# Scale before shift: the first projection of a hybrid encoder starts on half of its modulation, and the other half comes back as a bias

**Profiler page.** One profiled execution on the slowest core, in us unless ns is written; L12 is line 12 of the kernel. 1 busy time (PEld: TensorE's weight loads), 2 busy tenths in 40 slices (PEclk: granted clock), 3 DMA queues, 4 the chain that ended last, 5 costly groups with the idle time before them and its releaser, 6 DMA issues.

```text
span 1661.6 us, 25552 instructions
## 1 busy us (share of the span) xinstructions
PE 1574.3 (95%) x10434; PEld 1325.5 (80%) x10434; DVE 1146.5 (69%) x1256; ACT 958.3 (58%) x1171; POOL 105.4 (6%) x193
## 2 busy tenths in 40 slices
PE   5999889988999998999879999999999999999997
PEld 3999467768999997996847888888888888888885
DVE  2866541575444455446667888888888888888887
ACT  2553423555333445336747777777777777777775
POOL 2211000000000000000011010100201010000021
PEclk9999899998999999999989999999999999999999
DMA  9820886479552558359329999999999999999995
GB/s 316 248 85 2 310 311 207 148 243 244 152 150 92 168 180 299 102 189 361 120 83 323 358 367 385 359 386 363 381 372 365 381 358 385 363 373 363 370 377 193
DMA packets 268789, 450.05 MB, mean 271 GB/s; under 512 B 12772, under 2 KB 125629, under 8 KB 268657
## 3 DMA queue, kind: packets, MB, share of 16 engines
q1 hardware_dynamic: 264312, 433.72, 75.5%
q0 software_dynamic: 3632, 13.11, 2.0%
q10 hardware_dynamic: 720, 1.50, 0.3%
HBM read 423.78 MB, written 24.51 MB: 270 GB/s over the span
## 4 chain that ended last, share of the span: by engine, by line
PE 46%; DVE 2%; DMA 1%; ACT 1%; issue 0%; SPq 0%; DVEq 0%; ACTq 0%
PE bank L427 14%; PE bank L429 14%; PE bank L428 14%; PE bank L2735 1%; DMA slot_rows<-gate_rows_far 1%; DVE w_lo_late L2975 1%; PE bank L2708 1%; PE bank L2669 0%; PE bank L2719 0%; ACT w_hi_late L2827 0%; PE bank L2663 0%; DVE raw L3114 0%; DVE raw L3108 0%; DVE xT L3103 0%; PE bank L2794 0%
## 5 line engine op out<-in xcount | busy, mean ns | idle before, releaser
L2975 DVE TENSOR_TENSOR w_lo_late<-raw,w_hi_late 128x2048 fp32r<-128x2048 f32 x262 | 598.5, 2291 | 102.0 <-ACT w_hi_late L2827 100.2
L2827 ACT ACTIVATE w_hi_late<-raw 128x2048 fp32r<-128x2048 f32 x262 | 502.6, 1918 | 156.1 <-PE bank L429 155.2
L427 PE MATMUL bank<-w_hi_late,hg_hi 128*128 128x512 f32 (+1 forms) x768 | 292.4, 381 | 0.8 <-DVE w_lo_late L2975 0.8
L428 PE MATMUL bank<-w_lo_late,hg_hi 128*128 128x512 f32 (+1 forms) x768 | 289.4, 377 | 0.0
L429 PE MATMUL bank<-w_hi_late,hg_lo 128*128 128x512 f32 (+1 forms) x768 | 289.4, 377 | 0.0
L331 DVE TENSOR_TENSOR w_lo_main<-raw,w_hi_main 128x2048 fp32r<-128x2048 f32 (+1 forms) x50 | 112.4, 2249 | 89.3 <-ACT w_hi_main L323 89.3
L427 PEld LDWEIGHTS bank<-w_hi_late,hg_hi 128*128 128x128 f32 x768 | 144.6, 188 | 29.8 <-DVE w_lo_late L2975 1.2
L429 PEld LDWEIGHTS bank<-w_hi_late,hg_lo 128*128 128x128 f32 x768 | 144.6, 188 | 29.3
L428 PEld LDWEIGHTS bank<-w_lo_late,hg_hi 128*128 128x128 f32 x768 | 144.7, 188 | 28.0
L427 PE MATMUL bank<-w_hi_late,act_hi 128*128 128x512 f32 x352 | 142.1, 404 | 0.7 <-DVE w_lo_late L2975 0.7
L429 PE MATMUL bank<-w_hi_late,act_lo 128*128 128x512 f32 x352 | 139.6, 396 | 0.0
(11 more groups left out here) (528 smaller groups left out, 2758.8 us busy)
## 6 DMA issues: line engine op xcount, KB each, us to landing
raw<-in_moe_w_gate SPq DMA_DIRECT2D x88, 1024.0 KB, 7.3
raw<-in_moe_w_up SPq DMA_DIRECT2D x88, 1024.0 KB, 7.5
raw<-in_moe_w_down SPq DMA_DIRECT2D x88, 1024.0 KB, 6.3
ada_delta<-in_ada_w SPq DMA_DIRECT2D x32, 1024.0 KB, 7.9
raw<-in_gdn_w_in SPq DMA_DIRECT2D x16, 1024.0 KB, 10.2
slot_rows_far<-zero_row SPq DMA_DIRECT2D x1, 12288.0 KB, 38.9
raw<-in_ffn_w_gate SPq DMA_DIRECT2D x22, 512.0 KB, 4.4
raw<-in_ffn_w_up SPq DMA_DIRECT2D x22, 512.0 KB, 5.6
```

The lines of the kernel that those rows point to most:

```text
L427: pe.matmul(out, w_hi, x_hi, start=start, stop=False)
L428: pe.matmul(out, w_hi, x_lo, start=False, stop=False)
L2827: act.activation(k.w_hi[:, m % SPL, :], k.raw[:, k.slot(m), :], ACT.Copy).then_inc(k.hi_ready, 1)
L2975: dve.tensor_tensor(k.w_lo[:, m % SPL, :], k.raw[:, k.slot(m), :], k.w_hi[:, m % SPL, :], ALU.subtract).then_inc(k.raw_split, 1)
```

**Starting point.**

| | us |
|---|---|
| median of 3 runs | 1666.13 (1662.53 to 1666.99) |
| the profiled execution, its own time | 1663.43 |
| its span | 1661.6 |
| PE busy, DVE busy, ACT busy | 1574.3 (95%), 1146.5 (69%), 958.3 (58%) |

**Reference program.**

```python
sc = jax.nn.silu(c)
mod = (sc @ p['ada_w'][l] + p['ada_b'][l])[:, None, :]
sh_m, sc_m, gt_m, sh_f, sc_f, gt_f = jnp.split(mod, 6, axis=-1)
h = _rmsnorm(x, p['pre_mix_g'][l]) * (1 + sc_m) + sh_m
# _gdn_mixer:
proj = h @ w_in            # 1024 x 4096, and 16 gate columns
qkv, z, b_raw, a_raw = ...
xp = jnp.concatenate([conv_ctx, qkv], axis=1)     # causal 4-tap convolution, then SiLU
```

**Change tried.** The slabs of group 0 are loaded with the scale first (`first_block`). `setup_phase` multiplies only the four scale slabs and turns them (`first_pe`, `first_act`, `first_turn`, `first_dve`, part 0); the four shift slabs go into the ring of raw places between w_in slab 0 and slab 1 (`ring_order`), and PE multiplies them during slab 0 of the projection (`beside`). h is now scaled only. The split of w_in slab 0, done in `setup_phase` before, is the first thing ACT does in `conv_phase`, and on DVE it stands after two tiles of h. After slab 0's products comes `shift_sums`: the turn of the shift, then 48 products with the two shift columns as moving operand, against the same weights. From slab 1 on the two columns ride along, so that a product has 322 columns. `finish` copies the two extra columns of each bank to `bias`, waits for that, and adds them as the bias of its activations; for z this needs one activation for each stream. For the gates POOL adds the shift to h32 in 16 operations after slab 0. The ring's places move on by four, and the scratch areas that `delta_phase` lays into the ring are turned with them.

```diff
-    return [every[ADA_GROUP * g + j] for g in ADA_ORDER for j in range(ADA_GROUP)]
+    return [every[ADA_GROUP * g + first_block(g, j)] for g in ADA_ORDER for j in range(ADA_GROUP)]
+
+
+def first_block(g, j):
+
+    return (j + ADA_GROUP // 2) % ADA_GROUP if g == 0 else j
...
+        if n == first["w_in"] + 1:
+            order += [("ada", j) for j in range(ADA_GROUP // 2, ADA_GROUP)]
...
+    def first_pe(self, pe, n):
+
+        part, j = divmod(n, ADA_GROUP // 2)
+        block, half = divmod(first_block(0, n), 2)
+        bank = (self.ps[0], self.ps[7])[part]
+        self.ada_arrived(pe, n)
+        for q in range(KT // 2):
+            last = pe.matmul(bank[32 * q:32 * q + 32, :], self.c_pad[:, half * (KT // 2) + q, C_AT - 2 * block:C_AT - 2 * block + 32],
+                             self.ada_tile(n)[:, q, :], start=(j == 0), stop=(j == ADA_GROUP // 2 - 1))
+        last.then_inc(self.ada_read, 1)
+
+    def first_turn(self, pe, part):
+
+        pe.wait_ge((self.scale_copied, self.ada_copied)[part], 1)
+        bank = (self.ps[0], self.ps[6])[part]
+        for q in range(4):
+            last = pe.matmul(bank[:, 8 * q:8 * q + 8], self.ada_rows[:, q * P:(q + 1) * P], self.ada_sum[:], start=True, stop=True)
+        last.then_inc((self.scale_turned, self.ada_turned)[part], 1)
+
+    def first_act(self, act, part):
+
+        act.wait_ge(self.ada_read, (part + 1) * ADA_GROUP // 2)
+        act.activation(self.ada_rows[:], (self.ps[0], self.ps[7])[part][:], ACT.Copy).then_inc((self.scale_copied, self.ada_copied)[part], 1)
+
+    def first_dve(self, dve, part):
+
+        dve.wait_ge((self.scale_turned, self.ada_turned)[part], 1)
+        bank, blocks = (self.ps[0], self.ps[6])[part], (slice(2, 4), slice(0, 2))[part]
+        tiles = slice(4 * blocks.start, 4 * blocks.stop)
+        mod = self.mod[:, tiles, :].rearrange("p (j q) s -> p q j s", q=4)
+        bias = self.vec_a[:, tiles].rearrange("p (j q) -> p q j", q=4).unsqueeze(3).to_broadcast([P, 4, 2, 2])
+        got = bank[:, 0:32].rearrange("p (q j s) -> p q j s", q=4, j=4)[:, :, blocks, :]
+        return dve.tensor_tensor(mod, got, bias, ALU.add)
...
-            for n in range(ADA_GROUP - 1):
+            for n in range(ADA_GROUP // 2):
                 k.ada_load(sp, n)
-            k.load_through(sp, 0)
-            k.ada_load(sp, ADA_GROUP - 1)
-            k.load_through(sp, 2)
+            k.load_through(sp, 3)
...
-            k.ada_pe(pe, 2)
+            for n in range(2):
+                k.first_pe(pe, n)
...
-            k.ada_pe(pe, 2)
+            for n in range(2, 4):
+                k.first_pe(pe, n)
...
-            k.ada_pe(pe, 4)
-            k.ada_pe(pe, 1)
+            k.first_turn(pe, 0)
...
-            k.ahead_hi(act, 0)
-            k.ada_act(act, 4)
-            k.ada_act(act, 4)
-            k.ada_act(act, 1)
+            k.first_act(act, 0)
...
-            k.ahead_lo(dve, 0)
-            k.ada_dve(dve, 4)
-            k.ada_dve(dve, 1)
+            run(k.first_dve(dve, 0))
...
-            last = k.three(pe, banks[tile % len(banks)][:, 0:T], w_hi[:, q, c], w_lo[:, q, c], x_hi[:, kt, :],
-                           x_lo[:, kt, :], start=(kt == 0), stop=(kt == sum(n_k) - 1))
+            n = width if s or close_first is None else T
+            last = k.three(pe, banks[tile % len(banks)][:, 0:n], w_hi[:, q, c], w_lo[:, q, c], x_hi[:, kt, 0:n],
+                           x_lo[:, kt, 0:n], start=(kt == 0), stop=(kt == sum(n_k) - 1))
...
+        if close_first is not None and s == 0:
+            last = close_first(w_hi, w_lo)
         last.then_inc(k.split_read, 1)
...
+                    pe.wait_ge(shifted, shifted0 + 1)
...
+            def beside(s, step):
+                if s == 0 and step in (KT + 1, KT + 3, KT + 5, KT + 6):
+                    k.first_pe(pe, ADA_GROUP // 2 + (step - KT) // 2)
+                gate_products(s, step)
+
+            def shift_sums(w_hi, w_lo):
+                k.first_turn(pe, 1)
+                pe.wait_ge(shift_lo, shift_lo0 + 1)
+                for half in range(2):
+                    c = slice(half * P, (half + 1) * P)
+                    for kt in range(KT):
+                        last = k.three(pe, k.ps[half][:, T:T + 2], w_hi[:, kt, c], w_lo[:, kt, c], h_hi[:, kt, T:T + 2], h_lo[:, kt, T:T + 2],
+                                       start=(kt == 0), stop=(kt == KT - 1))
+                return last
+
             dense_tiles(k, pe, n0, n_slabs, [KT], h_hi, h_lo, k.ps[0:6], bank_free,
-                        lambda kt: pe.wait_ge(lo_done, lo0 + kt + 1), aside=gate_products)
+                        lambda kt: pe.wait_ge(lo_done, lo0 + kt + 1), aside=beside, width=T + 2, close_first=shift_sums)
 
         def read_before(s):
...
+                for t in (2 * s, 2 * s + 1):
+                    last = act.activation(bias[:, t, :], k.ps[t % 6][:, T:T + 2], ACT.Copy)
+                last.then_inc(bias_ready, 1)
+                act.wait_ge(bias_ready, bias0 + s + 1)
                 for t in (2 * s, 2 * s + 1):
                     bank = k.ps[t % 6]
                     if t < QKV_T:
                         if t >= 4:
                             act.wait_ge(conv_done, t - 3)
                             act.wait_ge(rows_kept, t - 3)
-                        act.activation(xp[:, t % 4, 3:3 + TP], bank[:, 0:TP], ACT.Copy)
-                        act.activation(xp[:, t % 4, TP + 6:T + 6], bank[:, TP:T], ACT.Copy).then_inc(xp_ready, 1)
+                        act.activation(xp[:, t % 4, 3:3 + TP], bank[:, 0:TP], ACT.Identity, bias=bias[:, t, 0:1])
+                        act.activation(xp[:, t % 4, TP + 6:T + 6], bank[:, TP:T], ACT.Identity, bias=bias[:, t, 1:2]).then_inc(xp_ready, 1)
                     else:
-                        act.activation(z_silu[:, t - QKV_T, :], bank[:, 0:T], ACT.Silu).then_inc(z_ready, 1)
-
+                        for part, (c0, n) in enumerate(STREAMS):
+                            last = act.activation(z_silu[:, t - QKV_T, c0:c0 + n], bank[:, c0:c0 + n], ACT.Silu, bias=bias[:, t, part:part + 1])
+                        last.then_inc(z_ready, 1)
+
+            k.ahead_hi(act, n0)
             for kt in range(KT):
                 act.wait_ge(scaled, scaled0 + kt + 1)
-                act.activation(h_hi[:, kt, :], h32[:, kt, :], ACT.Copy).then_inc(hi_done, 1)
-                if kt == KT - 2:
-                    k.ahead_hi(act, n0 + 1)
+                act.activation(h_hi[:, kt, 0:T], h32[:, kt, :], ACT.Copy).then_inc(hi_done, 1)
+            k.first_act(act, 1)
+            act.wait_ge(shift_kept, kept0 + 1)
+            act.activation(h_hi[:, :, T:T + 2], shift, ACT.Copy).then_inc(shift_hi, 1)
             k.ahead_hi(act, n0 + AHEAD - 1)
...
-                        last = dve.tensor_scalar(h32[:, kt, c0:c0 + n], k.x_normed(kt, s), k.coef[:, kt, s:s + 1],
-                                                 shift[:, kt, s:s + 1], ALU.mult, ALU.add)
+                        last = dve.tensor_scalar(h32[:, kt, c0:c0 + n], k.x_normed(kt, s), k.coef[:, kt, s:s + 1], None, ALU.mult)
                     last.then_inc(scaled, 1)
+                if kt == 1:
+                    k.ahead_lo(dve, n0)
                 if kt:
                     dve.wait_ge(hi_done, hi0 + kt)
-                    dve.tensor_tensor(h_lo[:, kt - 1, :], h32[:, kt - 1, :], h_hi[:, kt - 1, :], ALU.subtract).then_inc(lo_done, 1)
+                    dve.tensor_tensor(h_lo[:, kt - 1, 0:T], h32[:, kt - 1, :], h_hi[:, kt - 1, 0:T], ALU.subtract).then_inc(lo_done, 1)
+            k.first_dve(dve, 1).then_inc(shift_kept, 1)
+            dve.wait_ge(shift_hi, shift_hi0 + 1)
+            dve.tensor_tensor(h_lo[:, :, T:T + 2], shift, h_hi[:, :, T:T + 2], ALU.subtract).then_inc(shift_lo, 1)
             k.ahead_lo(dve, n0 + AHEAD - 1)
             for s in range(n_slabs):
                 k.ahead_lo(dve, n0 + s + AHEAD)
...
+
+            for t in range(4):
+                context(t)
+            pool.wait_ge(lo_done, lo0 + KT)
+            pool.wait_ge(shift_kept, kept0 + 1)
+            for kt in range(KT):
+                for s, (c0, n) in enumerate(STREAMS):
+                    last = pool.tensor_scalar(h32[:, kt, c0:c0 + n], h32[:, kt, c0:c0 + n], shift[:, kt, s:s + 1], None, ALU.add)
+            last.then_inc(shifted, 1)
+            for t in range(QKV_T):
+                if t >= 4:
```

25 lines of the change are left out of this document (16 added, 9 removed).

**Outcome.** Slower: a run takes 0.67% more time than it did.

The changed kernel took 1676.73 us in the median (1675.93 to 1680.71, 6 runs) against 1665.55 (6 runs) of the kernel before: ratio 1.0067, 95% interval 1.0050 to 1.0083: slower, clear of the interval, by 0.7%.

The account below looks back on a forecast made before the run. PE was taken to bound the kernel, busy 1574 of 1661.6 us. Slab 1 starting 3.3 us later, 0.66 for wider products and 0.75 at the phase's end sum to 4.7: 1666.1 becomes 1670.8 us, range 1665 to 1678.

Parts of the forecast that it names:

- the forecast's own range: Whole kernel: +2.5 to +7.5 us, 1668.6 to 1673.6, for the main forecast, given a chance of 0.55.
- the rival with the second fall of the clock: Behind slab 0: PE's clock falls again in the wait and two-column products; +11 us, 1677; chance 0.17.
- the ride: Slabs 1 to 15: 720 products of 322 columns instead of 320 cost 0.66 us more.
- Mark 1: First product of the projection: PE starts it at 36.4 instead of 42.2 us, 5.8 us earlier.
- Slab 0: First slab of the projection with four shift slabs: 13.0 us, 4.8 of them at half clock, ending at 49.4.
- The turn and the wait: Behind slab 0: the turn of the shift takes 0.94 us, then PE waits 0.8 us.
- 48 two-column products: Between slab 0 and slab 1: 0.10 us each, 4.8 us in all, bounds 3.3 and 7.1.
- The clock: Behind slab 0: a second fall through the 0.8 us wait and nearly empty products, chance 0.17; against it, PE dense before.
- The end: Behind the phase's last product: copies, a hand-over and four activations take 1.5 us, 0.75 more than before.
- POOL: 16 additions from 50.6 us, free unless one costs over 1.6 us; rival of POOL late: 1680, chance 0.06.
- the slab products are only moved: Up to slab 1: waits removed and waits put in are both 6.8 us; second turn and two-column products are new.

Follow-up runs that it names:

- the second set of runs: The changed kernel timed once more as it is, beside the kernel before; 1684.45 us, ratio 1.0108 to the kernel before.
- e1_wide: Changed kernel with its 48 shift-sum products over 256 columns in place of two; 1674.14 us, ratio 1.0057 to the kernel before.
- d1_no_ride: c1_combo with products of 320 columns from slab 1 on and no bias copies for them; 1670.63 us, ratio 1.0024.
- e4_before48: Kernel before, with 48 two-column products added behind its first slab, into columns nobody reads; 1671.91 us, ratio 1.0039.
- e2_few: Changed kernel with 6 of the 48 two-column products left and slab 1's split put ahead; 1669.87 us, ratio 1.0029.
- c3_shadow: c2_swap with two of four shift slabs multiplied before the first product, six setup loads, second slab's split ahead; 1663.88 us, ratio 1.0003.
- c1_combo: Changed kernel with 256-column shift sums, slab 0's split in the setup, shift slabs earlier and their turn inside slab 0; 1669.04 us, ratio 1.0031.
- c2_swap: c1_combo with the sums turned round: two shift columns stationary, 256 weight columns moving, 24 products for 48; 1670.35 us, ratio 1.0025.

**Why the prediction held in part.**

The time, 1676.7 us, lies inside the range (1665 to 1678) and on the side named likeliest, but outside the forecast's own range (1668.6 to 1673.6): what came true is the rival with the second fall of the clock, given 0.17. The price put on it (+11, 1677) agrees with the median, but in part by luck: the trace has a displacement of 15.5 us at the next block, 4.2 more than priced (2.5 from the later first product, 0.3 from slab 0 with its turn and wait, 1.0 each from slab 1 at half clock and from the ride, less 0.6 in the 48 products), and the second set of runs has 1.0108, some 18 us. Step by step:

- *Mark 1, 5.8 us earlier:* 3.3 were measured. The chain behind `mod` was right (5.5 forecast, 5.55 measured: split, first low part, first product). `mod` itself stood at 33.32 and not at 30.9: the turn took 1.84 us, not 0.94, because the clock fell as it began (0.72 in 31 to 32 us), and the normalisation began 1.3 us later than before and ran 0.7 us longer, at half clock in part. In e1_wide it began at 21.88 us as in the kernel before, and the first product stood at 37.31: 4.9 us earlier. The 0.9 us missing there is about what the turn cost at half clock (1.88 us for 0.94).
- *Slab 0, 13.0 us:* 13.1 measured, with no wait for a landing. That is luck: two terms were off and cancel. Half clock lasted 2.8 us after the first product (the granted clock is 0.66 in 41 to 42 us), not 4.8, under the lower bound of 3.8; it cost 1.4 us, not 2.25. A shift slab put off the products behind it by 1.08 us, and the first of them took 0.10 us longer to the next (46.01 to 46.26 us, for 0.147): 1.18 us each, 4.7 in all, not 3.7.
- *The turn and the wait, 0.94 and 0.8:* 0.95 and 0.96 us.
- *48 two-column products, 4.8 us at 0.10:* the step of the forecast that failed, with the clock that goes with it. They cost 0.112 us each at full clock, which is 5.4 us, inside the bounds; but they bring the clock down, and took 9.0. The Trainium skill (TensorE: Matmul & The Clock Gate, section on LDWEIGHTS) gives the time of a weight load as its number of columns over 1.2 GHz; for 128 columns that is an estimated 107 ns. The spacing of the two-column products agrees with it at full clock (0.112) and not at half clock (0.213). The prediction had weighed only that page's 81 ns for a pair.
- *The clock:* the prediction named the wait and the nearly empty products together, and weighed the fall by the wait ("PE was dense before"). e4_before48 has no wait and falls; e1_wide and e2_few have it and don't. In the changed kernel the clock falls with PE busy in every stretch. The Trainium skill (the same page, section on clock oscillation) speaks of gaps alone; this trace has a fall without one. Slab 1 took 9.94 us for 7.17, 2.8 more.
- *The ride, 0.66 us:* 1.7 from slab 1's first product to the last one (117.43 in e1_wide, 115.74 before), 2.4 against d1_no_ride. It was mis-sized by taking the share of columns. *The end, 0.75 us:* 0.8 (15.5 less 14.7). *POOL:* its 16 additions took 16.3 us in all, and PE never waited for them.

Sum of the profile: slab 1 begins 10.3 us later, 2.8 of half clock in it, 1.7 of ride at the last product, 0.8 at the end: 15.6, and 15.5 were read.

The larger point was in the prediction as a remark ("the slab products are only moved") and c3_shadow bears it out: with two of the four slabs' products in the idle time slab 0 ended 1.6 us earlier. In the setup of before, the shift's slab products lay beside loads that PE waited for anyway. The change puts them, the second turn and the new products behind the first product of a phase in which PE never waits, and leaves PE idle for 5.66 us just before it. Undone piece by piece (e1_wide, c1_combo, c2_swap, c3_shadow), the loss shrinks, by the ratios, from 11 us to 9.5, 5, 4 and 0.5, each within 2.5 to 3.5 us. By the start of the next block in the traces it shrinks from 15.5 to 9.2, 7.2, 4.9 and 3.0. The order is the same; the traces leave 3 us that the time doesn't show, and why the two differ, by up to 4 us, isn't known.

**What to carry to other kernels.**

An earlier start is worth what is taken out of waits, less what it moves from waits into the stretch that has none: list the moved instructions on the bounding engine as you list the new ones. A correction that is multiplied on its own as two moving columns still loads 128 columns of weights for each product (0.112 us here); turned round, with the two columns standing still and the weights moving, it needs half as many products, at 0.117 us each. And before narrow products are put in a stretch at full clock, price them at half clock, with the wide ones behind them.
